# Two-layer hybrid decoder trunk: norm stages with shared squares, a gain row on token rows and VectorE splitting the first weight group

## Chip, cores and metric

The kernel runs on one core of a Trainium2 chip. The metric is device time in microseconds (us) for one launch, which holds both layers; lower is better.

## What is computed

The reference runs two layers over 576 tokens (a prompt of 512 and 8 samples of 8 new tokens) of width 1024. The part that matters here:

```python
def rms_norm(x, g, eps=NORM_EPS):
    xf = x.astype(jnp.float32)
    y = xf * lax.rsqrt(jnp.mean(xf * xf, axis=-1, keepdims=True) + eps)
...
    h = rms_norm(x, P['rms_mix_g']) @ P['w_in']
...
    x = x + jnp.concatenate([oA, oB, oC], axis=-1) @ P['w_out']
    x = x + peer_ffn(rms_norm(x, P['rms_ffn_g']), P['pk_wq'], P['pk_keys'], P['pk_u'], P['pk_v'])
```

So each layer has two RMS norms with a gain vector of 1024, each followed at once by a large matrix product (with `w_in`, 3592 columns, and with `pk_wq`, 2048 columns), and one output projection with `w_out` (1024 columns). Between them lie three token mixers, and behind the second norm a feed-forward layer that picks rows of two tables of 16384 experts.

## The kernel before

All large products are made in three passes of a split: an operand is rounded to a high part (`hi`), and what rounding took off is kept as a low part (`lo`, the operand minus its high part). TensorE then adds hi times hi, hi times lo and lo times hi (`split_products`, L168 to L174).

The program is a list of stages, for each layer the same. A stage is a block in which each engine has its own written-out list of instructions, tied by semaphores; it ends in a barrier of all engines, so the next stage's instructions start together once the slowest engine is done. Nothing is scheduled by a planner: the order within an engine is the order in the source. SP's list issues the transfers.

The stages that the change touches, in the order of a layer:

- **The norm stage** (`norm_transposed`, L354). It is called twice in a layer, for the mixers (weights `w_in`) and for the feed-forward part (`pk_wq`), so it runs four times. SP loads the table of per-channel constants `cols` (L375), the table `rows` repeated on 128 partitions (L376) and the first two groups of 256 weight columns, 1 MB each (L378). ScalarE (ACT) squares the five tiles of 128 tokens with a running sum (L384), takes a root (L386), rounds the two weight groups (`hi_of`, L345), and later rounds the normed rows (L391). VectorE (DVE) scales the token rows by the inverse root (L407, result `xn`). TensorE transposes `xn` into PSUM in ten half tiles (L430). VectorE multiplies each half tile by the gain column of its channels, from `cols`, into an SBUF buffer `xg` (L414); ScalarE rounds that to the high part (L391); VectorE subtracts for the low part (L419). GpSimd (POOL) makes the low parts of both weight groups (`lo_of`, L351).
- **The stage behind each norm**: the input projection (L468) or the queries (L1846). TensorE starts on weight groups 0 and 1, whose parts were made in the norm stage; SP loads the groups from 2 on as the raw buffers come free (L483, L1859), ScalarE and GpSimd split them.
- **The output projection** (L1779). Two of four groups of `w_out` are in place at its start. ScalarE rounds group 0, then the eight channel blocks of the mixers' output `cat` (L1808), then group 1. GpSimd makes the low parts of the groups (L1818), VectorE those of `cat` (L1824). TensorE waits for group 0's low part and all of `cat` (L1796, L1798) and then runs 20 units; VectorE adds each to `x_sb` (L1829).

Of the kernel before, what the change touches and what calls it, by code (L numbers as in the profile page):

```python
# [21 lines left out]
F32 = mybir.dt.float32  # L22
# [6 lines left out]
P = 128  # L29
# [43 lines left out]
for _name, _n in (("mix_g", 8), ("ffn_g", 8), ("mu", 8), ("w0", 2), ("a0", 2), ("kk", 2), ("ka", 2),  # L73
                  ("rk", 2), ("ln_g", 2), ("ln_b", 2), ("conv", 24), ("subln", 1), ("dn_g", 1),
                  ("a_log", 2), ("dt", 2), ("lam_init", 1), ("lam_rest", 1), ("e_base", 1)):
    COLS[_name] = (sum(n for _, n in COLS.values()), _n)
# [107 lines left out]
def trunk(nc, t):  # L184

    ctx = ExitStack()
    with ctx:
# [142 lines left out]
        with nc.Fori(0, DEPTH) as layer:  # L330
# [23 lines left out]
            def norm_transposed(gain, weights):  # L354

                raw = w_raw(0)
                junk = slot(9)[:, 0:D]
                xn = slot(4, 5).rearrange("p (i n) -> p i n", n=SLOT)[:, :, 0:D]
                xg = slot(10, 5)[:, 0:10 * 512].rearrange("p (u k t) -> p u k t", u=10, k=4)
                with stage(nc, "par_in", "ssq_ready", "root_ready", "inv_steps", "xn_ready", "tr_done", "xg_ready", "hi_ready", "lo_ready",  # L360
                           "w_in0", "w_in1", "w_hi", "w_lo") as (
                        block, par_in, ssq_ready, root_ready, inv_steps, xn_ready, tr_done, xg_ready, hi_ready, lo_ready,
# [7 lines left out]
                    def gained(u):  # L370
                        return xg[:, u, :, 0:min(P, TOK - (u // 2) * P)]

                    @block.sync
                    def _(sp):
                        sp.dma_start(cols[:, :], at("cols")).then_inc(par_in, 16)  # L375
                        sp.dma_start(rows[:, :], t["rows"][L].broadcast_to([P, 512])).then_inc(par_in, 16)  # L376
                        for g in range(2):
                            sp.dma_start(raw[:, g], weights[:, :, g * WCH:(g + 1) * WCH]).then_inc(w_in[g], 16)  # L378

                    @block.scalar  # L380
                    def _(act):
                        sq = Steps(act, ssq_ready)
                        for i in range(TILES):
                            sq.link(act.activation(junk, x_sb[:, i, :], ACT.Square, accum_out=stat[:, i:i + 1]))  # L384
                        act.wait_ge(inv_steps, 1)
# [3 lines left out]
                        for u in range(TILES * 2):  # L389
                            act.wait_ge(xg_ready, u + 1)  # L390
                            act.copy(part(0, u), gained(u)).then_inc(hi_ready, 1)  # L391

                    @block.gpsimd
                    def _(pool):
                        pool.tensor_copy(x_split[:, 2 * XW:2 * XW + CH], C("ones")).then_inc(lo_ready, 1)
                        for g in range(2):
                            lo_of(pool, g, raw, w_hi, w_lo)

                    @block.vector
                    def _(dve):  # L400
                        st = Steps(dve, inv_steps)
                        dve.wait_ge(ssq_ready, TILES)
# [6 lines left out]
                        o, _ = COLS[gain]  # L409
                        for u in range(TILES * 2 + 2):  # L410
                            if u < TILES * 2:
                                w, hf = min(P, TOK - (u // 2) * P), u % 2
                                dve.wait_ge(tr_done, u + 1)
                                dve.tensor_tensor(gained(u), ps[:, u % 8, :].rearrange("p (k t) -> p k t", k=4)[:, :, 0:w],  # L414
                                                  bc(cols[:, o + 4 * hf:o + 4 * hf + 4], 2, w), ALU.mult).then_inc(xg_ready, 1)
                            if u >= 2:
                                v = u - 2
                                dve.wait_ge(hi_ready, v + 1)
# [2222 lines left out]
```

## Time and profile before

| | us |
|---|---|
| median of three runs | 4470.95 (4470.24 to 4481.84) |
| the profiled execution's own time | 4477.11 |
| its span, first to last instruction | 4475.3 |
| TensorE matmul busy | 3806.2 (85% of the span) |
| VectorE busy | 3231.9 (72%) |
| ScalarE busy | 1579.4 (35%) |
| GpSimd busy | 1274.2 (28%) |

The mean granted TensorE clock is 0.918 of full speed. The shares are means over stages with different limits. In the norm stages and at the head of the output projection TensorE does little, so what these stages cost is read from the order of time on the other engines, not from the shares. In the rows further down, a row of the order of time gives start, duration, engine, line, operation, output and inputs, a count where like instructions are merged, and in brackets the idle time before it with what ended it. A row of the busy time by stretch gives the stretch (from and to, from the span's start), its length, the busy time with the count of instructions of TensorE, of its weight loads, of VectorE, ScalarE and GpSimd, then TensorE's granted clock, the share of the DMA engines and GB/s.

### The profile page before, as it was taken

The page shows a single profiled execution, that of the slowest core. Times are in us where ns is not written, and L with a number is a line of the kernel's source. Part 1 is how long each engine was busy: PE and PEld are TensorE (multiplying, and loading weights), DVE is VectorE, ACT ScalarE, POOL GpSimd, SP SyncE. Part 2 cuts the span into 40 slices and gives each one's busy share as a digit, 9 for nine tenths or more (in the row PEclk, how much of TensorE's full clock was granted, in tenths as well). Part 3 has the DMA queues.
Part 4 walks back from the last instruction along what each step waited for, and adds up shares of the span by engine and source line. Part 5 has one row for each costly group of instructions (what it writes and reads, how often), then busy time and mean ns, then how long its engine had stood idle before and what let it go on. Part 6 is the DMA issues. An engine that isn't in the chain of part 4 may idle for free. (4 is left out here: it accounts for less than half of the span.)

```text
span 4475.3 us, 76383 instructions
## 1 busy us (share of the span) xinstructions
PE 3806.2 (85%) x29718; PEld 3492.1 (78%) x29718; DVE 3231.9 (72%) x5589; ACT 1579.4 (35%) x2940; POOL 1274.2 (28%) x864
## 2 busy tenths in 40 slices
PE   5976876935899999999969778679358999999998
PEld 5965866935788899999969568579357998999997
DVE  5565433898688788898854744339986888888887
ACT  2243102348433333333323331122484333333332
POOL 2300202200025444445323002012000365444452
PEclk9987977978999999999989878689689999999999
DMA  3211011103579999999721200111135799999997
GB/s 117 77 54 48 4 40 59 49 38 134 202 261 364 363 357 366 362 362 367 284 85 58 94 9 13 40 60 39 57 150 190 266 374 371 363 365 361 367 360 262
DMA packets 362026, 871.80 MB, mean 195 GB/s; under 512 B 25728, under 2 KB 180160, under 8 KB 357792
## 3 DMA queue, kind: packets, MB, share of 16 engines
q0 software_dynamic: 110592, 402.70, 22.8%
q1 hardware_dynamic: 214560, 332.53, 22.3%
q10 hardware_dynamic: 36608, 133.19, 8.3%
q8 instruction: 146, 2.39, 0.2%
q14 instruction: 120, 0.98, 0.1%
HBM read 805.56 MB, written 61.58 MB: 194 GB/s over the span
## 5 line engine op out<-in xcount | busy, mean ns | idle before, releaser
L2385 PE MATMUL ps<-w_split,c_split 128*128 128x512 f32 x4608 | 1096.2, 391 | 1.2 <-DVE c_split L2423 1.2
L171 PE MATMUL ps<-x_split,w_split 128*128 128x384 f32 (+1 forms) x3104 | 1012.4, 326 | 94.4 <-DVE w_split L2407 41.3
L173 PE MATMUL ps<-x_split,w_split 128*128 128x384 f32 (+1 forms) x3104 | 1006.2, 324 | 0.0
L172 PE MATMUL ps<-x_split,w_split 128*128 128x384 f32 (+1 forms) x3104 | 1005.2, 324 | 0.0
L2385 PEld LDWEIGHTS ps<-w_split,c_split 128*128 128x128 f32 x4608 | 861.1, 188 | 172.0 <-DVE c_split L2423 1.5
L171 PEld LDWEIGHTS ps<-x_split,w_split 128*128 128x128 f32 x3104 | 590.0, 190 | 116.8 <-POOLq L1917 29.1
L172 PEld LDWEIGHTS ps<-x_split,w_split 128*128 128x128 f32 x3104 | 589.9, 190 | 9.2
L173 PEld LDWEIGHTS ps<-x_split,w_split 128*128 128x128 f32 x3104 | 589.3, 190 | 0.0
L2430 DVE CUSTOM_DVE_ANT_0 arena<-arena 128x1024 f32<-128x1024 f32 x384 | 468.6, 1220 | 32.3 <-DMA arena<-pk_u_rows,arena 26.6
L2436 DVE SCALAR_TENSOR_TENSOR x_sb<-arena,x_sb 128x1024 f32<-128x1024 f32 x384 | 490.9, 1278 | 0.2
L2411 DVE TENSOR_TENSOR w_split<-arena,w_split 128x1024 fp32r<-128x1024 f32 x256 | 315.6, 1233 | 199.7 <-ACT w_split L2310 197.1
L2364 POOL DMA_INDIRECT arena<-pk_u_rows,arena x128 | 168.8, 1319 | 929.1 <-issue 548.2
L2364 POOL DMA_INDIRECT arena<-pk_v,rows_sb x256 | 314.6, 1229 | 316.7 <-DVE x_sb L2436 312.5
L351 POOL TENSOR_TENSOR w_split<-arena,w_split 128x2048 fp32r<-128x2048 f32 (+1 forms) x54 | 250.8, 4647 | 529.2 <-ACT w_split L345 529.2
L2364 POOL DMA_INDIRECT arena<-pk_u_rows,rows_sb x256 | 313.9, 1226 | 295.5 <-DVE arena L2430 274.3
L2310 ACT CAST w_split<-arena 128x1024 fp32r<-128x1024 f32 x256 | 268.9, 1050 | 305.1 <-PE ps L2385 268.6
L2407 DVE TENSOR_TENSOR w_split<-arena,w_split 128x1024 fp32r<-128x1024 f32 x256 | 312.3, 1220 | 64.6 <-ACT w_split L2304 64.6
L2039 PE MATMUL ps<-arena 128*128 128x128 f32 x1536 | 223.8, 308 | 152.3 <-ACT arena L2056 152.2
L2039 PEld LDWEIGHTS ps<-arena 128*128 128x128 f32 x1536 | 206.9, 217 | 169.8 <-ACT arena L2056 169.4
L2322 ACT CAST c_split<-arena 128x384 fp32r<-128x384 f32 x256 | 131.6, 514 | 552.4 <-DVE arena L2419 552.4
L2316 ACT ACTIVATE arena<-ps 128x384 f32<-128x384 f32 x256 | 125.8, 491 | 483.0 <-PE ps L173 483.0
L2304 ACT CAST w_split<-arena 128x1024 fp32r<-128x1024 f32 x256 | 268.6, 1049 | 52.1 <-DMA arena<-pk_u 37.1
(420 smaller groups left out, 5660.8 us busy)
## 6 DMA issues: line engine op xcount, KB each, us to landing
arena<-pk_u SPq DMA_DIRECT2D x256, 512.0 KB, 7.0
arena<-pk_v ACTq DMA_DIRECT2D x252, 512.0 KB, 7.6
g_scratch<-arena SPq DMA_DIRECT2D x24, 2048.0 KB, 6.3
arena<-w_in SPq DMA_DIRECT2D x28, 1024.0 KB, 5.5
arena<-g_scratch SPq DMA_DIRECT2D x32, 768.0 KB, 16.1
x_split<-g_scratch SPq DMA_DIRECT2D x32, 768.0 KB, 15.1
arena<-pk_wq SPq DMA_DIRECT2D x16, 1024.0 KB, 6.6
arena<-cache_k SPq DMA_DIRECT2D x32, 256.0 KB, 3.6
```

The lines of the kernel that those rows point to most:

```text
L171: pe.matmul(out, lhi, rhi, start=(n == 0), stop=False)
L172: pe.matmul(out, lhi, rlo, start=False, stop=False)
L173: last = pe.matmul(out, llo, rhi, start=False, stop=(n == len(terms) - 1))
L2039: last = pe.matmul(ps[:, 4 + 2 * (s % 2) + k // 4, (k % 4) * P:(k % 4 + 1) * P], ABs[s][:, 0, k], ABs[s][:, 1, k], start=True, stop=True)
L2304: act.copy(us[:, s, 0], u_raw[:, s]).then_inc(u_hi, 1)
L2310: act.copy(vs[:, s, 0], v_raw[:, s]).then_inc(v_hi, 1)
L2364: pool.indirect_dma_start(got[slot_of[n]], None, u_rows if kind == "u" else v_rows, bass.IndirectOffsetOnAxis(ap=rowid[SPARSE[k]][:, j:j + ...
L2385: done = pe.matmul(ps[:, 1 + 2 * j + n, :], c_of[hc], vs[:, s, hv, n * 512:(n + 1) * 512], start=first and m == 0, stop=last and m == 2, s ...
L2407: dve.tensor_tensor(us[:, s, 1], u_raw[:, s], us[:, s, 0].bitcast(F32), ALU.subtract).then_inc(u_ready, 1)
L2411: dve.tensor_tensor(vs[:, s, 1], v_raw[:, s], vs[:, s, 0].bitcast(F32), ALU.subtract).then_inc(v_ready, 1)
L2430: dve.tensor_tensor_reduce(out=g, in0=g, in1=near_x[i], scale=1.0, scalar=0.0, op0=ALU.mult, op1=ALU.add, accum_out=near_h[i][:, j:j + 1]) ...
L2436: dve.scalar_tensor_tensor(d, g, near_h[i][:, j:j + 1], d, ALU.mult, ALU.add).then_inc(row_done, 1)
```

## The change

In the norm stage, SP first loads the gain vector repeated on 128 partitions (`gain_row`), then the two weight groups, and `cols` and `rows` last. ScalarE squares three tiles and VectorE two. VectorE scales token rows and applies the gain row in one operation per tile, behind a wait for all three small loads (`par_in` at 48). The multiplication by gain columns after the transposes goes; ScalarE rounds, and VectorE subtracts, straight from PSUM. VectorE makes the low part of weight group 0; that of group 1 moves to GpSimd's list of the next stage. In the output projection VectorE makes the low part of group 0 ahead of `cat`'s, and GpSimd waits for `cat`'s low parts before it begins with group 1. The gains leave the table `cols` (71 columns become 55).

```diff
                     @block.sync
                     def _(sp):
+                        sp.dma_start(gain_row, t[gain][L].broadcast_to([P, D])).then_inc(par_in, 16)
+                        for g in range(2):
+                            sp.dma_start(raw[:, g], weights[:, :, g * WCH:(g + 1) * WCH]).then_inc(w_in[g], 16)
                         sp.dma_start(cols[:, :], at("cols")).then_inc(par_in, 16)
                         sp.dma_start(rows[:, :], t["rows"][L].broadcast_to([P, 512])).then_inc(par_in, 16)
-                        for g in range(2):
-                            sp.dma_start(raw[:, g], weights[:, :, g * WCH:(g + 1) * WCH]).then_inc(w_in[g], 16)
...
-                        for i in range(TILES):
-                            sq.link(act.activation(junk, x_sb[:, i, :], ACT.Square, accum_out=stat[:, i:i + 1]))
-                        act.wait_ge(inv_steps, 1)
+                        for i in ACT_SQ:
+                            sq.link(act.activation(junk[0], x_sb[:, i, :], ACT.Square, accum_out=stat[:, i:i + 1]))
+                        act.wait_ge(inv_steps, len(DVE_SQ) + 1)
                         act.activation(stat[:, 16:21], stat[:, 8:13], ACT.Sqrt).then_inc(root_ready, 1)
                         for g in range(2):
                             hi_of(act, g, raw, w_in, w_hi)
                         for u in range(TILES * 2):
-                            act.wait_ge(xg_ready, u + 1)
-                            act.copy(part(0, u), gained(u)).then_inc(hi_ready, 1)
+                            act.wait_ge(tr_done, u + 1)
+                            act.copy(part(0, u), turned(u)).then_inc(hi_ready, 1)
...
-                        pool.tensor_copy(x_split[:, 2 * XW:2 * XW + CH], C("ones")).then_inc(lo_ready, 1)
-                        for g in range(2):
-                            lo_of(pool, g, raw, w_hi, w_lo)
+                        pool.tensor_copy(x_split[:, 2 * XW:2 * XW + CH], C("ones")).then_inc(pad_ready, 1)
...
+                        for i in DVE_SQ:
+                            st.link(dve.tensor_tensor_reduce(out=junk[1], in0=x_sb[:, i, :], in1=x_sb[:, i, :], scale=1.0, scalar=0.0,
+                                                             op0=ALU.mult, op1=ALU.add, accum_out=stat[:, i:i + 1]))
+                        dve.wait_ge(ssq_ready, len(ACT_SQ))
...
+                        dve.wait_ge(par_in, 48)
                         for i in range(TILES):
-                            dve.tensor_scalar(xn[:, i, :], x_sb[:, i, :], stat[:, 24 + i:25 + i], None, ALU.mult).then_inc(xn_ready, 1)
-                        dve.wait_ge(par_in, 32)
...
+                            dve.scalar_tensor_tensor(xn[:, i, :], x_sb[:, i, :], stat[:, 24 + i:25 + i], gain_row, ALU.mult, ALU.mult).then_inc(xn_ready, 1)
+                        lo_of(dve, 0, raw, w_hi, w_lo)
+                        for u in range(TILES * 2):
+                            dve.wait_ge(hi_ready, u + 1)
+                            dve.tensor_tensor(part(1, u), turned(u), part(0, u).bitcast(F32), ALU.subtract).then_inc(lo_ready, 1)
...
                             if u >= 8:
-                                pe.wait_ge(xg_ready, u - 7)
+                                pe.wait_ge(lo_ready, u - 7)
...
-                    pool.sem_inc(lo_ready, 2)
-                    for g in range(2, len(groups)):
+                    pool.sem_inc(lo_ready, 1)
+                    for g in range(1, len(groups)):
                         lo_of(pool, g, raw, hi_ready, lo_ready, groups[g][2])
...
                     pool.tensor_copy(x_split[:, 2 * XW:2 * XW + CH], C("ones")).then_inc(cat_ready, 1)
-                    for g in range(D // WCH):
+                    pool.wait_ge(cat_ready, KC + 1)
+                    for g in range(1, D // WCH):
                         lo_of(pool, g, raw, hi_ready, lo_ready)
...
                 def _(dve):
+                    lo_of(dve, 0, raw, hi_ready, lo_ready)
                     for k in range(KC):
                         dve.wait_ge(cat_hi, k + 1)
```

(In the queries the same edit is made as in the input projection: `sem_inc(lo_ready, 1)` and groups from 1.)

How the edit moves instructions, at three places. First SP's list of the first norm stage; `mix_row` is the gain vector, `w_in` the two weight groups. Before:

```order
L375 ISA
L375 DMA cols_sb<-cols 128x71
L376 ISA
L376 DMA rows_sb<-rows 128x512
L378 ISA
L378 DMA arena<-w_in 128x8x256
```

and now:

```order
L376 ISA
L376 DMA arena<-mix_row 128x1024
L378 ISA
L378 DMA arena<-w_in 128x8x256
L378 ISA
L378 DMA arena<-w_in 128x8x256
L379 ISA
L379 DMA cols_sb<-cols 128x55
L380 ISA
L380 DMA rows_sb<-rows 128x512
```

The small tables stand behind both weight groups, and a row load of twice the size of `rows` stands ahead of them.

Second, VectorE's list of the same stage. Before (the last two rows alternate on to the end of the stage):

```order
L405 RECIPROCAL small<-small 128x5
L407 TENSOR_SCALAR arena<-x_sb,small 128x1024 x5
L414 TENSOR_TENSOR arena<-ps,cols_sb 128x512 x3
L419 TENSOR_TENSOR x_split<-arena,x_split 128x4x128
L414 TENSOR_TENSOR arena<-ps,cols_sb 128x512
```

and now, where the four ISA rows are the two squared tiles and their sums:

```order
L403 ISA arena,small<-x_sb 128x1024
L403 ISA small 128x1
L403 ISA arena,small<-x_sb 128x1024
L403 ISA small 128x1
L406 TENSOR_SCALAR small<-small 128x5
L408 RECIPROCAL small<-small 128x5
L411 SCALAR_TENSOR_TENSOR arena<-x_sb,small,arena 128x1024 x5
L351 TENSOR_TENSOR w_split<-arena,w_split 128x2048
L415 TENSOR_TENSOR x_split<-ps,x_split 128x4x128 x8
L415 TENSOR_TENSOR x_split<-ps,x_split 128x4x64 x2
```

The first L411 carries the wait for the three small loads; the low part of weight group 0 (L351) stands between the scaled rows and the ten subtractions.

Third, GpSimd's list around the output projection and the norm stage behind it (a minus is before, a plus is now):

```order
-L1814 UNCONDITIONAL_BRANCH
-L1816 CAST x_split<-cst 128x64
-L351 TENSOR_TENSOR w_split<-arena,w_split 128x2048 x4
+L1810 UNCONDITIONAL_BRANCH
+L1812 CAST x_split<-cst 128x64
+L351 TENSOR_TENSOR w_split<-arena,w_split 128x2048 x3
 L133 UNCONDITIONAL_BRANCH
 L137 ISA x8
-L393 UNCONDITIONAL_BRANCH
-L395 CAST x_split<-cst 128x64
-L351 TENSOR_TENSOR w_split<-arena,w_split 128x2048 x2
```

GpSimd keeps three of the four subtractions of the output projection and none of the norm stage's two; one of the two reappears at the head of the next stage.

## Rows read from the trace of the kernel before

**Rows 1.** Busy time by stretch: the four norm stages, then an output projection's head

```profile
30.11:62.12 32.01, 7.73 (x40) 6.89 (x40) 23.23 (x27) 17.78 (x25) 9.89 (x3) 0.82 0.26 75
748.47:775.87 27.40, 6.92 (x40) 6.68 (x40) 19.54 (x27) 15.11 (x23) 9.68 (x3) 0.66 0.30 88
2248.07:2277.63 29.56, 7.51 (x40) 6.88 (x40) 21.52 (x27) 17.16 (x25) 9.87 (x3) 0.62 0.26 82
2974.03:3001.55 27.52, 6.89 (x40) 6.65 (x40) 19.58 (x27) 15.12 (x23) 9.71 (x3) 0.66 0.29 87
671.30:687.70 16.40, 0.00 (x0) 0.02 (x1) 13.58 (x8) 8.28 (x10) 9.85 (x3) 0.50 0.29 88
```

**Rows 2.** Order of time, VectorE, the second norm stage

```profile
755.07 3.40 DVE L407 TENSOR_SCALAR arena<-x_sb,small 128x1024 f32<-128x1024 f32 x5
758.39 1.88 DVE L414 TENSOR_TENSOR arena<-ps,cols_sb 128x512 f32<-128x512 f32 x3
...
764.16 4.38 DVE L419 TENSOR_TENSOR x_split<-arena,x_split 128x512 fp32r<-128x512 f32 x1
...
769.66 0.68 DVE L414 TENSOR_TENSOR arena<-ps,cols_sb 128x512 f32<-128x512 f32 x1
770.26 0.67 DVE L419 TENSOR_TENSOR x_split<-arena,x_split 128x512 fp32r<-128x512 f32 x1
...
774.20 0.41 DVE L414 TENSOR_TENSOR arena<-ps,cols_sb 128x256 f32<-128x256 f32 x1
774.53 1.34 DVE L419 TENSOR_TENSOR x_split<-arena,x_split 128x512 fp32r<-128x512 f32 x3
```

**Rows 3.** Order of time, GpSimd, the second norm stage

```profile
758.54 9.45 POOL L351 TENSOR_TENSOR w_split<-arena,w_split 128x2048 fp32r<-128x2048 f32 x2 [9.43 <-ACT w_split L345]
```

**Rows 4.** Order of time, VectorE, the first norm stage

```profile
39.25 11.93 DVE L407 TENSOR_SCALAR arena<-x_sb,small 128x1024 f32<-128x1024 f32 x5
```

**Rows 5.** Order of time, SP's issues of the second norm stage

```profile
748.47 0.34 SPq L375 DMA_DIRECT2D cols_sb<-cols  x1
748.99 0.34 SPq L376 DMA_DIRECT2D rows_sb<-rows  x1
```

**Rows 6.** Order of time, ScalarE, the second norm stage

```profile
754.53 0.21 ACT L386 ACTIVATE small<-small 128x5 f32<-128x5 f32 x1 [0.30 <-DVE small L403]
...
759.45 1.90 ACT L345 CAST w_split<-arena 128x2048 fp32r<-128x2048 f32 x1 [0.98 <-DMA arena<-pk_wq]
```

**Rows 7.** Transfers issued in the second norm stage: count, size, median us to landing

```profile
rows_sb<-rows SPq DMA_DIRECT2D x1, 256.0 KB, 4.3
cols_sb<-cols SPq DMA_DIRECT2D x1, 35.5 KB, 1.9
```

**Rows 8.** Transfers of the whole run, same columns

```profile
x_sb<-x_prompt SPq DMA_DIRECT2D x1, 2048.0 KB, 9.4
...
arena<-ffn_row SPq DMA_DIRECT2D x2, 512.0 KB, 12.7
...
x_sb<-x_sample SPq DMA_DIRECT2D x1, 256.0 KB, 9.9
```

**Rows 9.** One line: count, duration ns min/median/max, first and last start

```profile
L2506 DVE SCALAR_TENSOR_TENSOR arena<-x_sb,small,arena x2: 1284/1284/1284, 1181.9 to 3409.8; 128x1024 f32<-128x1024 f32 x2
```

**Rows 10.** Order of time, engine by engine, the first output projection and just ahead

```profile
658.90 2.25 DVE L1762 SCALAR_TENSOR_TENSOR arena<-arena,small,ps 128x2048 f32<-128x2048 f32 x1
...
671.48 1.90 ACT L345 CAST w_split<-arena 128x2048 fp32r<-128x2048 f32 x1 [12.80 <-SPq L1787]
...
673.28 4.68 ACT L1808 CAST x_split<-arena 128x576 fp32r<-128x576 f32 x8
...
673.46 4.51 POOL L351 TENSOR_TENSOR w_split<-arena,w_split 128x2048 fp32r<-128x2048 f32 x1 [1.17 <-ACT w_split L345]
...
673.98 13.58 DVE L1824 TENSOR_TENSOR x_split<-arena,x_split 128x576 fp32r<-128x576 f32 x8 [3.09 <-ACT x_split L1808]
...
687.71 0.55 PE L171 MATMUL ps<-w_split,x_split 128*128 128x256 f32 x1 [22.16 <-DVE x_split L1824]
```

More of the change, by code:

```diff
@@ L72 @@
 COLS = {}
-for _name, _n in (("mix_g", 8), ("ffn_g", 8), ("mu", 8), ("w0", 2), ("a0", 2), ("kk", 2), ("ka", 2),
+for _name, _n in (("mu", 8), ("w0", 2), ("a0", 2), ("kk", 2), ("ka", 2),
                   ("rk", 2), ("ln_g", 2), ("ln_b", 2), ("conv", 24), ("subln", 1), ("dn_g", 1),
@@ L356, in norm_transposed @@
                 raw = w_raw(0)
-                junk = slot(9)[:, 0:D]
+                ACT_SQ, DVE_SQ = range(0, 3), range(3, TILES)
+                junk = (slot(9)[:, 0:D], slot(11)[:, 0:D])
+                gain_row = slot(10)[:, 0:D]
                 xn = slot(4, 5).rearrange("p (i n) -> p i n", n=SLOT)[:, :, 0:D]
-                xg = slot(10, 5)[:, 0:10 * 512].rearrange("p (u k t) -> p u k t", u=10, k=4)
-                with stage(nc, "par_in", "ssq_ready", "root_ready", "inv_steps", "xn_ready", "tr_done", "xg_ready", "hi_ready", "lo_ready",
+                with stage(nc, "par_in", "ssq_ready", "root_ready", "inv_steps", "xn_ready", "tr_done", "hi_ready", "lo_ready", "pad_ready",
                            "w_in0", "w_in1", "w_hi", "w_lo") as (
-                        block, par_in, ssq_ready, root_ready, inv_steps, xn_ready, tr_done, xg_ready, hi_ready, lo_ready,
+                        block, par_in, ssq_ready, root_ready, inv_steps, xn_ready, tr_done, hi_ready, lo_ready, pad_ready,
                         w_in0, w_in1, w_hi, w_lo):
@@ L401, in _ @@
                         st = Steps(dve, inv_steps)
-                        dve.wait_ge(ssq_ready, TILES)
+                        for i in DVE_SQ:
+                            st.link(dve.tensor_tensor_reduce(out=junk[1], in0=x_sb[:, i, :], in1=x_sb[:, i, :], scale=1.0, scalar=0.0,
+                                                             op0=ALU.mult, op1=ALU.add, accum_out=stat[:, i:i + 1]))
+                        dve.wait_ge(ssq_ready, len(ACT_SQ))
                         st.link(dve.tensor_scalar(stat[:, 8:13], stat[:, 0:5], 1.0 / D, EPS, ALU.mult, ALU.add))
@@ L405, in _ @@
                         st.link(dve.reciprocal(stat[:, 24:29], stat[:, 16:21]))
+                        dve.wait_ge(par_in, 48)
                         for i in range(TILES):
-                            dve.tensor_scalar(xn[:, i, :], x_sb[:, i, :], stat[:, 24 + i:25 + i], None, ALU.mult).then_inc(xn_ready, 1)
-                        dve.wait_ge(par_in, 32)
[L409 to L418, printed above, removed]
-                                dve.tensor_tensor(part(1, v), gained(v), part(0, v).bitcast(F32), ALU.subtract).then_inc(lo_ready, 1)
+                            dve.scalar_tensor_tensor(xn[:, i, :], x_sb[:, i, :], stat[:, 24 + i:25 + i], gain_row, ALU.mult, ALU.mult).then_inc(xn_ready, 1)
[3 more added lines that the diff above has]
+                            dve.tensor_tensor(part(1, u), turned(u), part(0, u).bitcast(F32), ALU.subtract).then_inc(lo_ready, 1)
                     @block.tensor
@@ L433, in trunk @@
             w_in_view = at("w_in").rearrange("(k p) n -> p k n", p=P)
-            norm_transposed("mix_g", w_in_view)
+            norm_transposed("mix_row", w_in_view)
             groups = ([("A", c, WCH) for c in range(0, A_COLS, WCH)] + [("ab", COL_AB, P)]
@@ L1832, in trunk @@
             wq_view = at("pk_wq").rearrange("(k p) n -> p k n", p=P)
-            norm_transposed("ffn_g", wq_view)
+            norm_transposed("ffn_row", wq_view)
             DENSE, LATE = (1, 2, 3), TILES - 1
@@ L1916, in _ @@
                 def _(pool):
-                    pool.sem_inc(lo_ready, 2)
-                    for g in range(2, 8):
+                    pool.sem_inc(lo_ready, 1)
+                    for g in range(1, 8):
                         lo_of(pool, g, raw, hi_ready, lo_ready)
@@ L2574, in put @@
         cols[:, :, o:o + n] = v
-    for name, src in (("mix_g", "rms_mix_g"), ("ffn_g", "rms_ffn_g"), ("mu", "rw_mu"), ("w0", "rw_w0"), ("a0", "rw_a0"),
+    for name, src in (("mu", "rw_mu"), ("w0", "rw_w0"), ("a0", "rw_a0"),
                       ("kk", "rw_kk"), ("ka", "rw_ka"), ("rk", "rw_rk"), ("ln_g", "rw_ln_g"), ("ln_b", "rw_ln_b"),
@@ L2587, in lay_out @@
     a["cols"] = cols
-    a["ffn_row"] = f("rms_ffn_g")
+    a["mix_row"], a["ffn_row"] = f("rms_mix_g"), f("rms_ffn_g")
     a["rows"] = np.concatenate([f("df_qn_g").reshape(DEPTH, P), f("df_kn_g").reshape(DEPTH, P)]
```

4 lines of the change are left out of this document (2 added, 2 removed).

## Prediction

> **What bounds the kernel now.** The change touches six short stretches, so I read those and nothing else: first the busy time by stretch [rows 1], then the order of time inside one of each kind [rows 2 to 6, 10], then how long transfers take [rows 7, 8].
>
> A norm stage runs from SP's first issue to VectorE's last subtraction: 32.01, 27.40, 29.56 and 27.52 us, 116.5 together [rows 1]. TensorE is busy for 7 to 8 of these, so each us saved here should come off the end. VectorE's list ends the stage, and GpSimd holds it up: while the two subtractions of L351 run, from 758.54 for 9.45 us [rows 3], an L419 that takes 0.67 us later on takes 4.38 us; the L414s beside them, with one input in PSUM, go on at 0.6 us each [rows 2]. In the first stage the same happens to the five L407s, 11.93 us against 3.40 [rows 4, 2]. So VectorE operations with their inputs in SBUF stand still while a GpSimd subtraction runs.
>
> At the head of the output projection the eight L1824s take 13.58 us under two such subtractions, and TensorE's first matmul at 687.71 waits for them, 22.16 us idle [rows 10].
>
> **The change part by part.** The 0.3% that a measurement of this kernel can tell is 13.4 us.
>
> *Output projection.* ScalarE has group 0's high part at 671.48 + 1.90 = 673.4 [rows 10]. VectorE then subtracts 2048 columns: 2.25 us for an operation of that size [rows 10], less 0.08 because an operation starts that much before the end recorded for the one ahead (0.68 long, next start 0.60 later [rows 2]), so 2.2. The eight subtractions of 576 columns follow at 0.60 × 576/512 = 0.675 each, 5.4 us, since GpSimd now waits for them. ScalarE's eight copies are done 4.68 us after 673.28 and stay ahead. End: 673.4 + 2.2 + 5.4 + 0.1 = 681.1. TensorE started 0.15 us behind VectorE's end, so it starts at 681.2 instead of 687.7: 6.5 us, and 13.0 over two layers. Group 1 on GpSimd (4.51 us [rows 10], 681.1 to 685.7) lies under TensorE's group 0, 120 matmuls, and the raw buffers' next loads still start a group ahead of their use. This term rests on durations alone and I take it whole.
>
> *Norm stage, VectorE's list.* Five L407 and ten L414 go. From the moment when its gain row may be used, VectorE now has five scaled rows at 1.28 − 0.08 = 1.2 [rows 9], 2.2 for weight group 0, eight subtractions at 0.60 and two at 0.33 [rows 2], 0.1 at the end: 6.0 + 2.2 + 5.5 + 0.1 = **13.8 us**. GpSimd is silent, so nothing stands still. TensorE's transposes and ScalarE's ten copies stay ahead of it: the last two half tiles wait for the first two subtractions, at 8.8 and 9.4 us of the 13.8, and are wanted only at 13.
>
> *Norm stage, the wait.* That moment is when all three small loads are in, and `cols` and `rows` now stand behind 2 MB of weights. The queue seems to land transfers in the order of issue: the 256 KB of `x_sample`, issued right behind the 2 MB of `x_prompt`, took 9.9 us to land, against 9.4 for those and 4.3 for 256 KB near the head of a queue [rows 8, 7]. The Trainium skill, "DMA: Bandwidth & Descriptors", section "Queues, rings and completion order", says that each DMA engine takes descriptors in ring order, though completion is not in order of issue; that case agrees.
>
> When does the last table land? Before, the second weight group landed when ScalarE took it, at 759.45, 11.0 us after SP's first issue [rows 5, 6]. Ahead of it went `rows`, which landed at 748.99 + 4.3 = 753.3, 2.9 us behind `cols` at 748.47 + 1.9 = 750.4 [rows 5, 7]. So 128 repeats of a 2 KB row cost about 2.9 us. The gain row is 128 repeats of 4 KB. Bounds: at 1 us for 256 KB, as `x_sample` trailed `x_prompt` (0.5 us later to issue, 0.5 longer to land), 2.0 us; by the byte, at `rows`' own rate, 5.8 us. I take 2.9, the price by the repeat, which lies nearer to the row of the same kind than to a plain load and leaves the weights where they were. `rows` behind the weights costs between 1.0, as `x_sample`, and 2.9; I take 1.9. So the wait ends 11.0 + 1.9 = **12.9 us** after the first issue; bounds 11.0 − 0.9 + 1.0 = 11.1 and 11.0 + 2.9 + 2.9 = 16.8.
>
> The Trainium skill, "SBUF — State Buffer", section "Summary: rules for kernel authors", gives 358 GB/s for loads from HBM. By it, as an estimate, the gain row is 1.5 us and `rows` 0.7, and the wait would end at 10.3; the trace's 2.9 us for 256 KB, some 90 GB/s, speaks against it for a repeated row.
>
> With 12.9 + 13.8 = 26.7 us a stage, four are 106.8: 9.7 less than before. Nearly all comes from the mixers' two stages (32.01 and 29.56), little from the other two (27.40, 27.52).
>
> *What is worth nothing.* Sharing the squares ends the root earlier, by two of ScalarE's five squares, but the root is done at 754.53 + 0.2, 6.3 us after the first issue [rows 6, 5], and the wait ends far behind that even without this gain. The lost rounding step between L414 and L391 was hidden too. If the tables landed early, these would count.
>
> *The next stage.* Group 1's low part, about 4.7 us (half of 9.45 [rows 3]), runs on GpSimd from that stage's start, under TensorE's work on group 0. VectorE's first operation there on `rows` may stand still for it. What waits for that is ScalarE's first copy out of PSUM, which is not due until TensorE's first unit of 24 matmuls is through. The load of group 3 is issued some 4 us later and has two groups' time. I cost all this at nothing; without the cover it would be up to 4.7 us four times.
>
> **Sum**: −13.0 − 9.7 = −22.7 us. Against the profiled execution's own 4477.1 that is 4454.4; the median of the runs is 6.2 us lower, so I forecast 4448.3. At the bounds of the wait: 4 × 24.9 = 99.6, so −29.9; 4 × 30.6 = 122.4, so −7.1.
>
> **The rivals.**
>
> *The tables don't wait for the weights.* Then VectorE starts at the root or at the gain row, whichever is later, and ScalarE binds: second weight group at 11.0, its rounding 1.9 [rows 6], ten copies of PSUM at the pace of the subtractions, 5.5, the last subtraction 0.5: about 19 us a stage, 76 for four, −40.5 − 13.0 = −53.5. The page on DMA allows completion out of order; the `x_sample` row speaks against it. 11 in 100.
>
> *Repeated rows cost by the byte.* The wait is at its upper bound, 16.8 us, the feed-forward norms get slower by 3 us each, and the sum is −7: no change that can be told. For it: `rows` is slow for its size. 17 in 100.
>
> *The gain row is as slow as the one other load of its kind.* `ffn_row`, also 512 KB of one repeated row, took 12.7 us to land [rows 8], there beside much other traffic. If it does here, it lands at 12.7, the weights 6.2 behind it (11.0 less the 4.8 at which `rows` had landed), `rows` 2.9 behind them: the wait ends at 21.8, a stage is 35.6 us, four are 142.4, +25.9 − 13.0 = +12.9: slower. It turns slower from a wait of 129.5/4 − 13.8 = 18.6 us on. Nothing else was in this queue ahead of `cols` and `rows`, which speaks against it. 6 in 100.
>
> The forecast keeps 66 in 100.
>
> **How the numbers follow.** The forecast's own range, −30 to −7, is 4441 to 4464. The range that I give, 4432 to 4466, adds a little on both sides for the spread of the runs (4470 to 4482 before) and leaves out the first rival and the third. Faster by over 13.4 us: the first rival and 61 of the forecast's 66 (a wait beyond 15.2 us would undo it), 0.72. Slower: half of the third rival, 0.03. The same: 0.25.
>
> **What would show it.** L411's first instruction in each norm stage should start about 13 us after SP's first issue and be released by a transfer of `rows`; five of them about 1.2 us apart; then L351 on VectorE at 2.2; then ten L415s without a gap; the stage about 27 us long in all four places. In the output projection the first matmul should come about 10 us behind ScalarE's first rounding instead of 16. If L411 starts at 7 us, the tables didn't wait; if at 17, the repeat costs by the byte. A first unit in the next stage that is copied out late would show that GpSimd's moved subtraction isn't covered. What would make the prediction wrong most cheaply is the landing of the last table: each us there is 4 us in the sum.

## The result and the profile after

| | before | after |
|---|---|---|
| median of five runs each | 4481.84 us (4470.24 to 4488.29) | 4448.91 us (4438.13 to 4451.01) |
| ratio of the runs, 95% interval | | 0.9923 [0.9905, 0.994] |
| the profiled execution's own time | 4477.11 us | 4439.97 us |
| its span | 4475.3 us | 4438.1 us |
| mean granted TensorE clock | 0.918 | 0.926 |

The kernel is faster by 0.8%; the interval of the ratio lies wholly below 1. The forecast was 4448.3 us, and two more runs of before than the prediction had seen moved its median from 4470.95 to 4481.84. So the agreement of the absolute time is closer than the agreement of the gain, and the gain is what the steps below are held against.

The busy time by stretch, kernel after: the four norm stages, each from SP's first issue to VectorE's last subtraction, then the first output projection from ScalarE's first rounding to TensorE's first matmul.

```profile
30.62:56.10 25.48, 6.86 (x40) 6.24 (x40) 16.51 (x22) 15.01 (x21) 0.04 (x1) 0.97 0.37 114
731.97:757.52 25.55, 7.71 (x40) 7.08 (x40) 16.51 (x22) 12.69 (x19) 0.87 (x1) 0.67 0.38 114
2231.79:2256.72 24.93, 7.35 (x40) 6.72 (x40) 16.54 (x22) 14.96 (x21) 0.24 (x1) 0.64 0.38 119
2933.58:2958.97 25.39, 7.78 (x40) 7.15 (x40) 16.50 (x22) 12.68 (x19) 0.87 (x1) 0.66 0.39 115
...
661.64:671.36 9.72, 0.00 (x1) 0.03 (x1) 7.64 (x9) 8.28 (x10) 0.30 (x2) 0.50 0.34 109
```

Against [rows 1] the four norm stages take 101.35 us instead of 116.5, 15.1 less. VectorE's 20 to 23 busy us became 16.5, and of GpSimd's ten less than one is left. All four stages are now of one length within 0.6 us, because all four end the same way. VectorE begins later than before (the first scaled row 11.2 to 11.8 us after SP's first issue, where it was 6.6 to 9.1), but its list from there to the end takes 13.72 us where it took 20.8 to 22.9. For the output projection, the first rounding to the first matmul took 16.23 us before (671.48 to 687.71 [rows 10]) and takes 9.72 now, 6.5 less.

The order of time in the first norm stage of after. SP's issues:

```profile
30.62 0.38 SPq L376 DMA_DIRECT2D arena<-mix_row  x1
31.18 1.03 SPq L378 DMA_DIRECT2D arena<-w_in  x2
32.40 3.28 SPq L379 DMA_DIRECT2D cols_sb<-cols  x1
35.86 0.35 SPq L380 DMA_DIRECT2D rows_sb<-rows  x1
```

ScalarE rounds the two weight groups:

```profile
38.65 1.90 ACT L345 CAST w_split<-arena 128x2048 fp32r<-128x2048 f32 x1 [1.51 <-DMA arena<-w_in]
41.58 1.90 ACT L345 CAST w_split<-arena 128x2048 fp32r<-128x2048 f32 x1 [1.04 <-DMA arena<-w_in]
```

VectorE, from the end of the root on (L408 is the reciprocal, L411 the scaled rows, L351 the low part of weight group 0, L415 the ten subtractions):

```profile
37.24 0.19 DVE L408 RECIPROCAL small<-small 128x5 f32<-128x5 f32 x1 [1.69 <-ACT small L388]
42.38 6.07 DVE L411 SCALAR_TENSOR_TENSOR arena<-x_sb,small,arena 128x1024 f32<-128x1024 f32 x5 [4.95 <-DMA rows_sb<-rows]
48.37 2.29 DVE L351 TENSOR_TENSOR w_split<-arena,w_split 128x2048 fp32r<-128x2048 f32 x1
50.57 5.53 DVE L415 TENSOR_TENSOR x_split<-ps,x_split 128x512 fp32r<-128x512 f32 x10
```

The root is done at 37.43, and VectorE then does nothing for 4.95 us, until the table `rows` has landed. It isn't `rows` that it needs: the gain row, which it needs, was issued at 30.62. From 42.38 to 56.10 it runs without a gap, 13.72 us. The wait ends 0.8 us behind the landing of the second weight group (41.58, when ScalarE is released), 11.76 us after SP's first issue; in the other three stages 11.83, 11.21 and 11.67.

The same view around the first output projection of after:

```profile
661.64 1.90 ACT L345 CAST w_split<-arena 128x2048 fp32r<-128x2048 f32 x1 [12.78 <-SPq L1783]
...
663.57 2.29 DVE L351 TENSOR_TENSOR w_split<-arena,w_split 128x2048 fp32r<-128x2048 f32 x1 [2.52 <-ACT w_split L345]
665.78 5.43 DVE L1822 TENSOR_TENSOR x_split<-arena,x_split 128x576 fp32r<-128x576 f32 x8
...
671.29 4.57 POOL L351 TENSOR_TENSOR w_split<-arena,w_split 128x2048 fp32r<-128x2048 f32 x1 [8.85 <-DVE x_split L1822]
...
671.36 0.55 PE L171 MATMUL ps<-w_split,x_split 128*128 128x256 f32 x1 [15.65 <-DVE x_split L1822]
```

Eight subtractions take 5.43 us where they took 13.58 [rows 10], and GpSimd begins after them, when TensorE does.

**What the edited stages don't account for.** They give 15.1 + 2 × 6.5 = 28.1 us; the two profiled executions differ by 37.1. The other 9 us lie outside the edited stages: the second layer's mixer is 12.9 us shorter and the first layer's 3.8, while the feed-forward stretches are 2.1 and 5.4 us longer. Each of these stretches also holds the stage behind a norm, with its one moved subtraction. That doesn't explain the mixers: from the load of `tails` to the store of `o_tails`, which spans the input projection, it is 198.6 and 198.5 us before and 198.5 and 198.9 after. Two views of busy time show where some of it lies, for a stretch of the second layer's mixer that the change doesn't touch, with the same 960 matmuls in it, before:

```profile
2779.02:2846.97 67.95, 58.44 (x960) 52.71 (x960) 17.54 (x46) 4.09 (x19) 0.00 (x0) 0.67 0.05 17
```

and after:

```profile
2755.07:2816.11 61.04, 51.34 (x960) 46.53 (x960) 17.51 (x46) 4.09 (x19) 0.00 (x0) 0.80 0.06 19
```

VectorE and ScalarE are busy for the same time to 0.03 us. TensorE's granted clock is 0.67 in one and 0.80 in the other, means between its two levels (1.2 and 2.4 GHz, 0.50 and 1.00 of full speed). Whether the change brings that about or each execution draws it anew is what the first experiment asks.

### The profile page after: what moved, and what is told of

The parts are those of the page before. It is cut to its first block and busy times, and to the rows that moved or that the text cites. A ratio compares the mean times of both kernels' runs of the same rounds, so it can differ in the third digit from the quotient of the medians.

```text
span 4438.1 us, 76361 instructions
## 1 busy us (share of the span) xinstructions
PE 3796.1 (86%) x29718; PEld 3482.1 (78%) x29718; DVE 3207.3 (72%) x5571; ACT 1568.1 (35%) x2924; POOL 1248.8 (28%) x858
## 3 DMA queue, kind: packets, MB, share of 16 engines
q1 hardware_dynamic: 215136, 334.60, 22.6%
## 5 line engine op out<-in xcount | busy, mean ns | idle before, releaser
L173 PE MATMUL ps<-x_split,w_split 128*128 128x384 f32 (+1 forms) x3104 | 1005.7, 324 | 0.0
L173 PEld LDWEIGHTS ps<-x_split,w_split 128*128 128x128 f32 x3104 | 589.0, 190 | 0.0
L351 POOL TENSOR_TENSOR w_split<-arena,w_split 128x2048 fp32r<-128x2048 f32 (+1 forms) x48 | 220.3, 4590 | 531.6 <-ACT w_split L345 410.4
## 6 DMA issues: line engine op xcount, KB each, us to landing
x_split<-g_scratch SPq DMA_DIRECT2D x32, 768.0 KB, 15.9
```

What stands on the lines that cost most here:

```text
L173: last = pe.matmul(out, llo, rhi, start=False, stop=(n == len(terms) - 1))
```

## The experiments

The first question is which parts of the change make the 28 us, and whether the other 9 belong to it; the second, what the wait on the tables costs and why. The theory from the profile is that the gain is that of the edited stages alone, and that in the norm stages it is cut short by the wait for `cols` and `rows`. Its rivals are written with each run. The first four kernels were timed beside the same runs of before (median 4477.89 us, 4464.65 to 4489.57).

### The changed kernel, unaltered

No edit: `after_again` is the changed kernel.

> The changed kernel once more, unaltered. In its first profile the four norm stages took 25.5, 25.6, 24.9 and 25.4 us (15.1 less than before in all), the two output projections 13.0 less, and the mixers, which the change does not touch, 16.7 less, while the feed-forward stretches took 7.5 more. Theory A (the change saves only in the stages that it edits, 28 us, and the rest is the granted clock of TensorE, which differs between executions): the four norm stages repeat within 0.3 us each, but the second layer's stretch from the load of lora to the output of the states, 249.5 us in the first profile and 260.0 in the kernel before, comes out elsewhere, anywhere in 249 to 262, with a granted clock to match; ratio to before 0.992 to 0.996. Theory B (the edit makes the mixers faster too): that stretch stays within 1 us of 249.5 and the first layer's within 1 us of 250.5.

Measured: 4451.28 us (4439.8 to 4452.57), ratio 0.9938 [0.992, 0.9956]. The norm stages took 24.96, 25.4, 25.3 and 25.43 us, 101.1 together, and the output projection's head 9.72. The stretch of the second layer's mixer shown above took 65.42 us this time, at a granted clock of 0.71, against 61.04 and, before, 67.95:

```profile
2753.95:2819.37 65.42, 55.91 (x960) 50.30 (x960) 17.52 (x46) 4.09 (x19) 0.00 (x0) 0.71 0.05 18
```

The longer stretch that the expectation names, from the load of `lora` to the output of the states, came out at 254.5 us in the second layer (249.5 in the first profile) and 249.7 in the first layer (250.5).

So the edited stages repeat to 0.3 us in their sum, and the unedited stretch doesn't: of its 6.9 us of gain 4.4 were gone in the next execution of the same kernel. Single norm stages move more than the 0.3 us expected, by up to 0.5 (25.48 and 24.96 us), all of it in the wait. The 28.1 us of the edited stages are a ratio of 0.9937 on the profiled execution's own time, which lies in the interval of both measurements. What is left over is not needed to explain either.

### The output projection alone

`op_only` is the kernel before with this:

```diff
+                    pool.wait_ge(cat_ready, KC + 1)
-                    for g in range(D // WCH):
+                    for g in range(1, D // WCH):
...
+                    lo_of(dve, 0, raw, hi_ready, lo_ready)
```

> The kernel before with the edit of the output projection alone. Theory A: TensorE's first matmul of the projection comes 9.7 us behind the start of ScalarE's first rounding instead of 16.2, in both layers, 13.0 us in all; the norm stages keep 32.0, 27.4, 29.6 and 27.5 us; ratio 0.997, not clear of noise by much. Theory B (the projection's share is taken back, because group 1's low part now starts only when TensorE does, and TensorE waits for it): the first matmul comes as early, but a gap of over 1 us shows before the sixth unit, and the ratio is 0.999 to 1.000.

Measured: 4463.8 us (4447.07 to 4478.23), ratio 0.9967 [0.9951, 0.9984]. First rounding to first matmul is 9.71 us in both layers. The order of time in the first layer, VectorE:

```profile
672.48 2.29 DVE L351 TENSOR_TENSOR w_split<-arena,w_split 128x2048 fp32r<-128x2048 f32 x1 [2.52 <-ACT w_split L345]
674.69 5.43 DVE L1826 TENSOR_TENSOR x_split<-arena,x_split 128x576 fp32r<-128x576 f32 x8
```

The 13.0 us stand by themselves: 0.9971 from the stages, inside the interval. Nothing is given back behind the head: from TensorE's first matmul to the start of the next norm stage it is 60.6 us in both layers of `op_only`, and before it was 60.8 and 60.7.

One part of the expectation failed. The norm stages, not edited here, took 32.00, 27.89, 32.11 and 27.75 us, 119.75 together instead of 116.5. Most of it is in the third, where the five L407s stand longer under GpSimd's subtractions than they did in the first profile; before, and in `op_only`:

```profile
2256.47 7.69 DVE L407 TENSOR_SCALAR arena<-x_sb,small 128x1024 f32<-128x1024 f32 x5
...
2246.56 11.92 DVE L407 TENSOR_SCALAR arena<-x_sb,small 128x1024 f32<-128x1024 f32 x5
```

So the norm stages of before do not repeat as those of after do. Their gain of 15.1 us is counted from one execution; counted from this one it is 18.4, and the whole change 31.4 us instead of 28.1 (0.9930, also in both intervals).

### The norm stages alone

`norm_only` is the changed kernel with the output projection as before:

```diff
-                    pool.wait_ge(cat_ready, KC + 1)
-                    for g in range(1, D // WCH):
+                    for g in range(D // WCH):
...
-                    lo_of(dve, 0, raw, hi_ready, lo_ready)
```

> The changed kernel with the output projection as before. Theory A: norm stages of 25.5, 25.6, 24.9 and 25.4 us, 15 us in all, ratio 0.996 to 0.997; the two halves of the change add up to the whole. Theory B (the halves overlap or help each other): the norm stages come out over 1 us from these lengths, or the halves' ratios miss the whole by more than their intervals.

Measured: 4450.11 us (4447.38 to 4470.87), ratio 0.9941 [0.9922, 0.9959]; norm stages 24.89, 25.26, 24.98 and 25.47 us, the output projection's head back at 16.2. The stages do what was expected of them, 15.9 us less than in the first profile of before. By these alone the ratio would be 0.9964, a little above the end of the interval; against the 119.75 us of `op_only` it is 19.2 us less and 0.9957, inside. Which of the two is the rule for before wasn't measured. The halves' ratios add up to a gain of 0.92%, against 0.77 and 0.62% for the whole in its two measurements, which the intervals of some 0.18% on each can't tell apart. The runs of this kernel spread over 23 us. Its profiled execution was the slowest of them, with 71.10 us in the mixer stretch that took 61.04 above.

### The gain row on a semaphore of its own

`gain_sem`: VectorE waits for the gain row alone, and SP waits for the two tables at the stage's end.

```diff
-                        sp.dma_start(gain_row, t[gain][L].broadcast_to([P, D])).then_inc(par_in, 16)
+                        sp.dma_start(gain_row, t[gain][L].broadcast_to([P, D])).then_inc(gain_in, 16)
...
+                        sp.wait_ge(par_in, 32)
...
-                        dve.wait_ge(par_in, 48)
+                        dve.wait_ge(gain_in, 16)
```

> The changed kernel with the gain row on a semaphore of its own: VectorE waits for that row alone, and SP holds the stage open for cols and rows, which stay behind the weights. Theory A (the wait for the last table sets the norm stage): the first scaled tile starts at the root or at the gain row, 4 to 7 us after SP's first issue instead of 11.2 to 11.8; ScalarE then binds (second weight group at 11, its rounding 1.9, ten copies at 0.6), and a stage is 18.5 to 19.5 us, some 25 us less in all four than the changed kernel, ratio to before 0.986 to 0.989. Theory B (the stage is set by the second weight group or the tables' landing anyway, since the next stage needs them): a stage is no shorter than 23 us, and the ratio stays at 0.992.

Measured: 4431.65 us (4413.73 to 4434.87), ratio 0.9884 [0.9862, 0.9906]. It beats both kernels: its slowest run is faster than the fastest of `after_again` (4439.8). The busy time by stretch, the four norm stages:

```profile
30.64:51.21 20.57, 7.56 (x40) 6.94 (x40) 16.51 (x22) 14.52 (x21) 0.04 (x1) 1.00 0.46 142
728.49:747.37 18.88, 6.35 (x40) 5.73 (x40) 16.60 (x22) 11.81 (x19) 0.87 (x1) 0.73 0.49 155
2222.43:2242.87 20.44, 7.41 (x40) 6.79 (x40) 16.38 (x22) 14.35 (x21) 0.00 (x0) 0.67 0.46 144
2930.13:2948.98 18.85, 6.36 (x40) 5.73 (x40) 16.59 (x22) 11.81 (x19) 0.87 (x1) 0.73 0.48 155
```

78.7 us, 37.8 less than before; with the output projection 50.8, a ratio of 0.9887, against 0.9884 measured. The second stage in the order of time, VectorE and then ScalarE:

```profile
732.86 6.07 DVE L412 SCALAR_TENSOR_TENSOR arena<-x_sb,small,arena 128x1024 f32<-128x1024 f32 x5
738.84 2.29 DVE L351 TENSOR_TENSOR w_split<-arena,w_split 128x2048 fp32r<-128x2048 f32 x1
741.83 5.54 DVE L416 TENSOR_TENSOR x_split<-ps,x_split 128x512 fp32r<-128x512 f32 x10 [0.70 <-ACT x_split L394]
```

```profile
739.41 1.90 ACT L345 CAST w_split<-arena 128x2048 fp32r<-128x2048 f32 x1 [1.05 <-DMA arena<-pk_wq]
741.21 4.55 ACT L394 CAST x_split<-ps 128x512 fp32r<-128x512 f32 x10
```

VectorE starts 4.37 us after SP's first issue, right behind the root, and waits for no transfer. It later stands still for 0.70 us, until ScalarE has rounded the second weight group (landed at 739.41, 10.9 us after the first issue) and the first half tile. So the next bound of this stage is ScalarE behind the weights. In the mixers' two stages it isn't: there the root is 6.8 us after the first issue, and 6.8 + 13.7 = 20.5 us is what they take. I had expected 18.5 to 19.5 in all four and had left that out.

### The tables ahead of the weights

`tables_first` keeps the wait for all three loads and only changes SP's order:

```diff
                         sp.dma_start(gain_row, t[gain][L].broadcast_to([P, D])).then_inc(par_in, 16)
-                        for g in range(2):
-                            sp.dma_start(raw[:, g], weights[:, :, g * WCH:(g + 1) * WCH]).then_inc(w_in[g], 16)
                         sp.dma_start(cols[:, :], at("cols")).then_inc(par_in, 16)
                         sp.dma_start(rows[:, :], t["rows"][L].broadcast_to([P, 512])).then_inc(par_in, 16)
+                        for g in range(2):
+                            sp.dma_start(raw[:, g], weights[:, :, g * WCH:(g + 1) * WCH]).then_inc(w_in[g], 16)
```

> The changed kernel with cols and rows loaded behind the gain row and ahead of the weight groups; the wait for all three stays. Theory A (the queue lands transfers in the order of issue, so the wait in the changed kernel is the weights' 2 MB): the first scaled tile starts 6 to 8.5 us after SP's first issue instead of 11.2 to 11.8; the second weight group lands 2 to 3 us later than its 11.0, ScalarE then binds, and a stage is 21 to 22.5 us instead of 24.9 to 25.5. Theory B (what takes time is the repeated rows themselves, wherever they stand): the first scaled tile still starts past 10 us, and a stage is 24 us or longer.

Measured, one run beside one of before (4479.51 us): 4426.63 us; norm stages 20.56, 20.18, 20.88 and 20.59. The first norm stage in the order of time, SP and then VectorE:

```profile
30.57 0.38 SPq L376 DMA_DIRECT2D arena<-mix_row  x1
31.13 0.37 SPq L377 DMA_DIRECT2D cols_sb<-cols  x1
31.68 0.33 SPq L378 DMA_DIRECT2D rows_sb<-rows  x1
32.20 1.01 SPq L380 DMA_DIRECT2D arena<-w_in  x2
```

```profile
37.19 0.19 DVE L408 RECIPROCAL small<-small 128x5 f32<-128x5 f32 x1 [1.69 <-ACT small L388]
37.41 6.07 DVE L411 SCALAR_TENSOR_TENSOR arena<-x_sb,small,arena 128x1024 f32<-128x1024 f32 x5
```

The first scaled tile follows the reciprocal at once, 6.84 us after the first issue instead of 11.76. In the feed-forward stages, where the root comes at 4.3 us, VectorE still waits 2.0 and 2.6 us for `rows` and starts at 6.3 and 6.9. The wait of the changed kernel to past 11 us is thus the place of the tables behind the weights in SP's list. The price: the second weight group lands at 12.0, 12.2, 12.9 and 12.6 us after the first issue, where it landed at 11.0, 11.0, 10.4 and 10.9 in after, 1.6 later in the mean. That is all but off the end here, since VectorE's 13.7 us from the root or the tables on are longer (its list takes 13.9 and 14.0 in the second and third stage). I had expected 2 to 3 us later, ScalarE to bind and 21 to 22.5 us a stage; the weights lost less and VectorE binds. Between this kernel and `gain_sem` one run doesn't decide; by the stages `gain_sem` is 3.5 us shorter (78.7 against 82.2).

### All squares on ScalarE

```diff
-                ACT_SQ, DVE_SQ = range(0, 3), range(3, TILES)
+                ACT_SQ, DVE_SQ = range(0, TILES), range(0, 0)
```

`squares_act` makes this edit in the changed kernel, `gain_sem_squares` in `gain_sem`.

> The changed kernel with all five squares on ScalarE, as before the change. Theory A (the wait for the tables covers the root): the root comes 2.4 us later, still ahead of the tables, and the norm stages stay at 24.9 to 25.5 us. Theory B (sharing the squares is part of the gain): each stage is 2 us or more longer.

> The version with the gain row on its own semaphore, and all five squares on ScalarE. Theory A (there the root starts the chain in the mixers' norms, and ScalarE's copies nearly bind in the feed-forward norms): the mixers' two stages go from 20.5 to 22.9 us (the whole 2.4 us of two squares), the feed-forward ones from 18.9 to 20.5. Theory B (the squares are covered there too): no stage moves by over 0.5 us.

Measured, one run each: 4451.74 and 4428.41 us. VectorE in the first norm stage of `squares_act`:

```profile
39.45 0.19 DVE L408 RECIPROCAL small<-small 128x5 f32<-128x5 f32 x1 [1.69 <-ACT small L388]
41.70 6.07 DVE L411 SCALAR_TENSOR_TENSOR arena<-x_sb,small,arena 128x1024 f32<-128x1024 f32 x5 [2.06 <-DMA rows_sb<-rows]
```

The root comes 2.3 us later after the first issue than in after, and the wait still ends behind it; the four stages (24.88, 25.36, 25.91 and 25.33) take 101.5 us against 101.35. The third is above the 25.5 expected, since the weights landed later there (11.4 us, and `rows` again 0.8 behind). In the second kernel nothing covers the root:

```profile
39.72 0.19 DVE L409 RECIPROCAL small<-small 128x5 f32<-128x5 f32 x1 [1.69 <-ACT small L389]
39.95 6.07 DVE L412 SCALAR_TENSOR_TENSOR arena<-x_sb,small,arena 128x1024 f32<-128x1024 f32 x5
```

The stages take 22.85, 20.32, 22.82 and 20.32 us, 2.3 and 1.4 more than in `gain_sem`. Sharing the squares is worth nothing in the change as it stands, and 7.6 us once the tables don't hold the stage up (86.3 against 78.7). The single times of the two kernels (4428.41, and 4431.65 for the median of `gain_sem`) can't show 7.6 us against runs that spread over 21.

### The low part of group 0 back on GpSimd

`lo0_pool`, in the norm stage of the changed kernel alone:

```diff
                         pool.tensor_copy(x_split[:, 2 * XW:2 * XW + CH], C("ones")).then_inc(pad_ready, 1)
+                        lo_of(pool, 0, raw, w_hi, w_lo)
...
-                        lo_of(dve, 0, raw, w_hi, w_lo)
```

> The changed kernel with weight group 0's low part back on GpSimd in the norm stage. Theory A (VectorE operations with both inputs in SBUF stand still while a GpSimd subtraction runs, and only then): GpSimd runs it from the end of ScalarE's first rounding, about 10 us after SP's first issue, for 4.5 us, the first scaled tile takes about 4 us instead of 1.28, the ten subtractions that read PSUM run at 0.6 us, and a stage is 0.3 to 1.0 us longer, since VectorE is rid of 2.2 us. Theory B (GpSimd's work beside VectorE is harmless here): the scaled tiles stay at 1.28 us, and a stage is 2.2 us shorter.

Measured, one run: 4445.88 us; norm stages 25.23, 25.53, 25.76 and 25.65, 102.2 together, 0.8 more than in after. The first stage in the order of time, GpSimd and then VectorE:

```profile
40.07 4.50 POOL L351 TENSOR_TENSOR w_split<-arena,w_split 128x2048 fp32r<-128x2048 f32 x1 [9.38 <-ACT w_split L345]
```

```profile
41.94 8.50 DVE L412 SCALAR_TENSOR_TENSOR arena<-x_sb,small,arena 128x1024 f32<-128x1024 f32 x5 [4.48 <-DMA rows_sb<-rows]
50.36 5.52 DVE L415 TENSOR_TENSOR x_split<-ps,x_split 128x512 fp32r<-128x512 f32 x10
```

The five scaled tiles take 8.50 us instead of 6.07: VectorE may begin at 41.94, GpSimd's subtraction ends at 44.57, and the 2.4 us more are nearly all of that overlap. The ten subtractions behind it, with one input in PSUM, take 5.52 us as ever. The Trainium skill, "SBUF — State Buffer", section "Who interferes with whom", says that a VectorE instruction with two inputs in SBUF contends with a GpSimd instruction that reads SBUF, and that whichever came first keeps the shared ports to its end. This stage agrees, with the 2.4 us beside it. The loss is small because VectorE is rid of the 2.2 us of L351 at the same time: its list takes 13.9 to 14.0 us in the four stages instead of 13.72. That is 0.2 to 0.3 us a stage, at the low end of the 0.3 to 1.0 expected.

## Why the prediction was right, and where a size was off

*The output projection, 13.0 us.* Right to the tenth: 6.5 us in each layer, and 13.0 for `op_only`. The working from durations (2.2 + 5.4 + 0.1 behind the first rounding) gave 9.7, and 9.72 was measured.

*VectorE's list in the norm stage, 13.8 us.* Right: 13.72 in each of the four stages, without a gap, with the low part of group 0 at 2.29 and the ten subtractions at 5.53.

*The wait, 12.9 us after the first issue.* The mechanism was right, as `tables_first` shows by taking it away: VectorE waits for the last small table, which lands behind the weights. Its size was off, and this is the term that was mis-sized. The prediction had 11.0 for the weights and 1.9 for `rows` behind them. Measured: 10.96, 11.01, 10.37 and 10.86 for the weights, 0.8 us for `rows` in every stage, under the lower bound of 1.0 for that step. Together the waits sum to 46.5 us instead of 51.6, which is 5.1 of the 5.4 us by which the edited stages gained more than the 22.7 forecast.

The step that failed is "128 repeats of a 2 KB row cost about 2.9 us". That was the difference between the landing times of two small transfers issued one behind the other at the head of the queue [rows 5, 7]. It tells how long such a load takes, not how long it holds up what is behind it or comes after what is ahead. Where the loads stand among 2 MB of weights, the runs show less: 0.8 us for `rows` behind the weights, 1.6 for `cols` and `rows` together ahead of them (`tables_first` against after), and about 1.3 for the gain row (the weights landed at 12.4 us in the mean in `tables_first`, behind all three loads, and at 11.2 before, behind the two tables). The gain row was charged the same 2.9, but this error cancelled, since it was set against the `cols` and `rows` that it replaced: the weights landed 0.4 us earlier than before in the mean (10.8 against 11.2). The nearest row for the step would have been `x_sample` behind `x_prompt` [rows 8], from which the lower bound had come.

The Trainium skill's 358 GB/s ("SBUF — State Buffer", section "Summary: rules for kernel authors") had given 10.3 us for the wait, as an estimate. The 11.2 to 11.8 measured lie between that and 12.9; for `rows` behind the weights its 0.7 agrees with the 0.8 of this trace.

*Sharing the squares, nothing; the next stage's moved subtraction, nothing.* Both held, but for 0.8 us a stage in the queries that stay open. The first is shown by `squares_act`. The second shows in the first stage after the norm, kernel after, in the order of time: GpSimd, VectorE, ScalarE:

```profile
57.40 4.55 POOL L351 TENSOR_TENSOR w_split<-arena,w_split 128x2048 fp32r<-128x2048 f32 x1 [26.74 <-issue]
...
58.71 3.27 DVE L639 COPY arena<-small 128x8 f32<-128x8 f32 x1 [1.64 <-DMA small<-tails]
...
62.57 0.40 ACT L542 COPY arena<-ps 128x288 f32<-128x288 f32 x1 [4.62 <-PE ps L173]
```

A VectorE copy of eight columns, 0.18 us long before, takes 3.27 us under GpSimd's subtraction, to its end at 61.95. ScalarE's first copy out of PSUM waits for TensorE (L173), not for that, at 62.57. In this stage the cover was there, with 0.6 us to spare, and the stretch over the input projection kept its length in both layers (above). In the queries TensorE runs from its first matmul on without a pause of over 0.3 us, for 127.0 and 126.9 us before and for 127.7 and 127.8 after. The 0.8 us fit the granted clock, which in the first layer rises from 0.50 to 1.00 1.7 us later in after; in `norm_only`, with the same edit, the two are 126.4 and 127.8 us. Whether the change has a part in that was not tried.

*The rivals.* The tables did wait (against the first). The price by the byte needed the gain row to hold the weights up by 5.8 us and the wait to end at 16.8; it held them up by about 1.3, and the wait ended at 11.2 to 11.8. The rival that ended slower needed a landing of the gain row at 12.7 us; it landed in 4.1 to 4.7 (below). The first rival's size was tested by `gain_sem`, which does what that rival described: 78.7 us for the four stages against the 76 estimated. That estimate let ScalarE bind in all four and missed that in the mixers' stages the root comes late enough for VectorE to bind.

*The median.* The forecast took 6.2 us off the profiled execution's own time, for the median of three runs; five put the median above it. So the forecast's base was 10.9 us too low (4470.95 against 4481.84) and its gain 10.2 us too small (22.7 against the 32.9 between the medians). That these cancel, and 4448.3 stands beside 4448.91, is luck.

*Open.* Why TensorE is granted more clock in an execution than in another over the same instructions was not tried. In the one stretch shown it is worth 4.4 us between two executions of the changed kernel, and over the kernels here it took 61.0 to 71.1 us. Nor was it tried how often the norm stages of before take 116.5 and how often 119.75 us.

## What to carry to other kernels

A semaphore that counts several loads waits for the last of them in the queue: before moving a small load behind a large one, look at who waits on the same counter, and give what is needed first its own semaphore or its own place at the front (here 22.6 us more by the stages, 19.6 by the medians, where the whole change brought some 30). An improvement further up, such as the shared squares, is worth nothing until that wait is gone, and can be judged only with it gone. When pricing a load's place in a queue, use a row in which it stood behind or ahead of a stream, not the time that it takes to land by itself.

## What the hardware showed unexpectedly

Two lines of the view of single source lines, kernel after, the first for the load of `cols` issued behind 2 MB of weights (count, then duration of the issue in ns, min/median/max):

```profile
L379 SPq DMA_DIRECT2D cols_sb<-cols x4: 1887/2625/3276, 32.4 to 2935.6; - x4
```

and the gain row's time to land:

```profile
DMA to landing us min/median/max: 4.1/4.3/4.7
```

The issue itself held SP for 1.9 to 3.3 us, where an issue of the same table takes 0.34 near the head of the queue [rows 5], and 0.35 to 0.77 in `tables_first`. SP has one more load to issue behind it, so `rows` too was issued late (35.86 instead of some 33); whether that, or the weights' transfers, sets its landing was not separated. The late issue isn't all of it: from its own issue `rows` took 6.4 to 6.9 us to land, and 4.3 to 5.2 ahead of the weights in the kernel before. And near the head of the queue, with the weights behind it, a repeated row's time to land hardly depends on its length: 4.3 to 5.2 us for 2 KB, 4.1 to 4.7 for 4 KB.
